# The 2 MB stores of the PEER gates, issued by ScalarE on the activations' queue in place of SyncE

**Trace summary.** One profiled execution on the slowest core, in us unless ns is written; L12 is line 12 of the kernel. 1 busy time (PEld: TensorE's weight loads), 2 busy tenths in 40 slices (PEclk: granted clock), 3 DMA queues, 4 the chain that ended last, 5 costly groups with the idle time before them and its releaser, 6 DMA issues. The chain is left out here.

```text
span 4036.8 us, 62214 instructions
## 1 busy us (share of the span) xinstructions
PE 3707.5 (92%) x20734; PEld 3237.6 (80%) x20734; DVE 3179.1 (79%) x5860; ACT 2005.9 (50%) x3715; POOL 1218.2 (30%) x969
## 2 busy tenths in 40 slices
PE   7997988999999899999989999688888898899998
PEld 4886877888888788888867777567888888799997
DVE  5997789988876588888885766678977766688887
ACT  3123336888888522222235555334587877233333
POOL 1332213333333344444432222131332222233231
PEclk9998999999999999999999999798999999899999
DMA  5451137999999899999961222223798999999996
GB/s 219 163 162 58 52 115 252 342 356 344 347 345 355 312 400 385 388 384 384 390 250 60 89 90 79 74 84 93 254 312 296 314 306 310 332 374 373 373 373 235
DMA packets 421134, 1052.08 MB, mean 261 GB/s; under 512 B 35908, under 2 KB 180292, under 8 KB 415940
## 3 DMA queue, kind: packets, MB, share of 16 engines
q1 hardware_dynamic: 259648, 539.80, 38.3%
q0 software_dynamic: 119808, 436.26, 29.1%
q10 hardware_dynamic: 41472, 73.42, 5.0%
HBM read 933.97 MB, written 115.34 MB: 260 GB/s over the span
## 5 line engine op out<-in xcount | busy, mean ns | idle before, releaser
L143 ACT ACTIVATE w_hi<-w_raw 128x1024 fp32r<-128x1024 f32 x536 | 568.1, 1060 | 1158.9 <-PE psum L1435 828.2
L175 PE MATMUL psum<-h_hi,w_hi 128*128 128x512 f32 (+1 forms) x2208 | 857.8, 389 | 98.4 <-PEq L758 31.8
L176 PE MATMUL psum<-h_lo,w_hi 128*128 128x512 f32 (+1 forms) x2208 | 827.7, 375 | 0.0
L177 PE MATMUL psum<-h_hi,w_lo 128*128 128x512 f32 (+1 forms) x2208 | 824.6, 373 | 0.0
L1433 PE MATMUL psum<-a_hie,w_hi 128*128 128x512 f32 (+1 forms) x2048 | 739.0, 361 | 44.8 <-DVE a_loe L1522 44.8
L1286 POOL DMA_INDIRECT u_rowsg<-in_peer_u_rows,expert_idx x416 | 462.7, 1112 | 1051.4 <-DVE u_rowsg L1017 922.0
L154 DVE TENSOR_TENSOR w_lo<-w_raw,w_hi 128x1024 fp32r<-128x1024 f32 x424 | 519.0, 1224 | 325.3 <-ACT w_hi L143 304.0
L1435 PE MATMUL psum<-a_hie,w_lo 128*128 128x512 f32 (+1 forms) x2048 | 731.7, 357 | 0.0
L1434 PE MATMUL psum<-a_loe,w_hi 128*128 128x512 f32 (+1 forms) x2048 | 731.4, 357 | 0.0
L1414 POOL DMA_INDIRECT v_rowse<-in_peer_v,expert_idx x416 | 452.5, 1088 | 752.4 <-DVE row_sume L1531 739.5
L154 POOL TENSOR_TENSOR w_lo<-w_raw,w_hi 128x1024 fp32r<-128x1024 f32 x116 | 295.1, 2544 | 914.5 <-ACT w_hi L143 914.5
(11 more groups left out here) (287 smaller groups left out, 5580.0 us busy)
## 6 DMA issues: line engine op xcount, KB each, us to landing
w_raw<-in_peer_u SPq DMA_DIRECT2D x256, 512.0 KB, 5.9
w_raw<-in_peer_v SPq DMA_DIRECT2D x256, 512.0 KB, 5.8
gates<-stageg SPq DMA_DIRECT2D x27, 2048.0 KB, 16.5
acts<-act_gg ACTq DMA_DIRECT2D x128, 256.0 KB, 6.1
gte<-gates SPq DMA_DIRECT2D x32, 1024.0 KB, 8.4
act_fe<-acts SPq DMA_DIRECT2D x128, 256.0 KB, 6.6
ada_rows<-in_ada_rows SPq DMA_DIRECT2D x48, 512.0 KB, 3.8
acts<-act_gg ACTq DMA_DIRECT2D x128, 176.0 KB, 4.7
```

The source lines that it names most:

```text
L143: act.activation(self.weights(s)[0], self.raw[:, slot, :], ACT.Copy).then_inc(self.hi_done, 1)
L175: pe.matmul(out, wh, hi[:, k], start=(k == 0), stop=False)
L176: pe.matmul(out, wh, lo[:, k], start=False, stop=False)
L177: last = pe.matmul(out, wl, hi[:, k], start=False, stop=(k == KC - 1))
```

**Timings so far.**

| what | value |
|---|---|
| time, median of 3 runs | 4036.46 us (4035.6 to 4038.33) |
| time of the profiled execution | 4038.56 us |
| its span | 4036.8 us |
| busy: PE, PEld, DVE, ACT, POOL | 3707.5, 3237.6, 3179.1, 2005.9, 1218.2 us |
| layer 0, 815 to 1100 us: PE and ACT busy | 285.00 and 242.53 of 285.00 us; DMA share 0.98, 349 GB/s |
| layer 1, 2900 to 3430 us: PE and ACT busy | 471.37 and 426.31 of 530.00 us; DMA share 0.91, 306 GB/s |
| stores of gates, whole kernel | 27 of 2048.0 KB by SyncE, first at 697.2, last at 3431.3 us |
| store of gates, issue to landing | 9.4 / 16.5 / 22.5 us (least, median, most) |

**Reference program.**

```python
def peer_ffn(h, w_q, keys, u_tab, v_tab):
    q = (h @ w_q).astype(jnp.float32).reshape(bn, t, PEER_HEADS, 2, PEER_HALF)
    s = jnp.einsum('bthcd,hckd->bthck', q, keys.astype(jnp.float32))
    s_top, i_top = lax.top_k(s, PEER_TOPK)
    ...
    best_s, pos = lax.top_k(cand_s, PEER_TOPK)
    idx = jnp.take_along_axis(cand_i, pos, axis=-1)
    gates = jax.nn.softmax(best_s, axis=-1)
    ...
    def experts(args):
        hh, ii, gg = args
        pre = jnp.einsum('ced,cd->ce', jnp.take(u_tab, ii, axis=0), hh)
        act = jax.nn.gelu(pre.astype(jnp.float32), approximate=False).astype(hh.dtype)
        return jnp.einsum('ce,ced->cd', act * gg, jnp.take(v_tab, ii, axis=0))
```

**Patch.** The store of a half of `stage` is issued by ScalarE right behind the copy of the half's last group, once that copy is done, and so on the queue on which ScalarE issues the spills of the activations. SyncE no longer issues it, and no longer waits for that copy. What waits for a store's landing stays as it was.

```diff
@@ store_group(g), ScalarE
                     act.activation(stage[:, s % 2, :, 4 * x:4 * x + 4],
                                    t.psum[:, 4 + g % 2, :].rearrange("p (t j) -> p j t", j=NKEYS),
                                    ACT.Copy).then_inc(g_cp, 1)
+                    if x == STAGE_G - 1:
+                        act.wait_ge(g_cp, g + 1)
+                        act.dma_start(g_dram[:, :, s].rearrange("g i x -> i g x"), stage[:, s % 2].rearrange(
+                            "p (g j) t -> p g (j t)", j=QUAD)).then_inc(stored[s % 2], 16)
@@ SyncE
-                def store(g):
-                    s = g // STAGE_G
-                    sp.wait_ge(g_cp, g + 1)
-                    sp.dma_start(g_dram[:, :, s].rearrange("g i x -> i g x"),
-                                 stage[:, s % 2].rearrange("p (g j) t -> p g (j t)", j=QUAD)).then_inc(stored[s % 2], 16)
                 for p in range(END):
                     if p % KC == 0:
                         load(p // KC + RAW)
...
-                    g = group_at.get(p - 4, 0)
-                    if g % STAGE_G == STAGE_G - 1:
-                        store(g)
-                if at(groups - 1) + 4 >= END:
-                    store(groups - 1)
```

**Outcome.** Slower: a run takes 3.5% more time than it did.

The changed kernel takes 4179.93 us (median of 4 runs, 4176.08 to 4181.76) against 4036.66 us before (4 runs, 4035.6 to 4038.33): 1.0353 times as long, 95% interval 1.0337 to 1.0369. The prediction was 3996 us.

The account below looks back on a forecast made before the run. The prediction took ScalarE to set the pace in the second layer's gates stage: 53.6 us of load waits saved, less 5.4 for issuing stores and 8 for late spills, gives 40 us less, 3996 us, range 3978 to 4024.

Parts of the forecast that it names:

- The waits for loads would go: Second layer's gates stage: with the store off SyncE's queue, nearly all of ScalarE's 53.6 us of weight-load waits would go.
- The price of the next issue: ScalarE's issue of the spill following each store: the forecast gave it no added cost, leaving a spill at 0.54 us.
- The store's own price: Second layer's gates stage: ScalarE waits for its copy and issues the store, 0.54 us each, 5.4 us for ten.
- The first layer would change little: First layer's gates stage: TensorE is busy nearly without a gap, ScalarE has some slack, so sixteen stores should change little.
- Late spills: Second layer: spills behind stores land after 18.9 us, buffers are wanted after 19.4 us; 8 us allowed in all.
- the rival told beside the forecast: Second layer: loads halve the store's rate, ScalarE waits 13.6 us at ten stores; 88 us more, 4124 us; slower 0.07.

**Why the prediction was wrong.**

The prediction was 40 us less; the kernel became 143 us slower (4179.93 against 4036.66 us).

**The main cause.** A store of the gates goes out in 4096 runs of 512 bytes. Behind it, ScalarE's next DMA, the spill of the activations, is issued on the same queue, and that issue holds the engine for 8.1 us by the median of 25, 4.9 us at the least and 11.2 at the most, where a spill's issue otherwise takes 0.34 us. ScalarE, which makes the operands of TensorE's gate matmuls and the high parts of the weights, stands still so long at every store: 128.0 us in fifteen waits in the first layer, 86.5 us in ten in the second. TensorE runs dry behind it: in the first layer it was idle 71.5 us longer. That it is the runs in the queue is shown by two kernels that change only how the store goes out: with the same 2 MB in 128 long runs, in one DMA at the same place, the longest issue of a spill was 0.909 us and the kernel took 3990.45 us (its experts read gates from a tensor filled from outside); in four parts of 1024 runs, a group apart, it took 4005.49 us. That the queue is ScalarE's own is shown by a third: with the spills issued by SyncE, behind the same store of ScalarE, no issue of a spill lasted over 1.413 us, and the kernel took 3957.24 us. The trace of before says the same the other way round: while SyncE's stores were under way, no issue of a spill on ScalarE lasted over 0.374 us. That the issue waits for room in the queue is the reading that fits these runs; how many runs a queue takes before it holds its engine was not measured.

**The waits for loads would go: right.** The prediction held that in the second layer loads behind the store on SyncE's queue cost ScalarE 53.6 us. After the change no load is waited for there; loads land in 4.6 us by the median. Without any store the second layer's gates stage takes 631.3 us against 682.3 before, so about 51 us were to be had, and with the store in long runs 48.9 us of them were.

**The price of the next issue: the step that failed.** The prediction charged ScalarE 0.54 us for each store, what a spill had cost it (5.4 us for ten), and 8 us for spills that land late. The issue of the spill behind a store it left at its old price. The store's own price was right: ScalarE stood idle 0.52 us at one, the issue of 0.39 us within them, and 5.2 us at ten. But the issues of the ten spills behind them cost 86.5 us, which the sum had at nothing: what a spill of 128 runs costs on a queue that is nearly empty is no measure of what it costs behind 4096 runs. The trace of before had the measure, on the other engine: the load that SyncE issued right behind a store. Here is that pair in the timeline of before:

```profile
3141.18 0.40 SPq L1300 DMA_DIRECT2D gates<-stageg  x1
3141.62 8.84 SPq L138 DMA_DIRECT2D w_raw<-in_peer_u  x1
```

and the issue times of SyncE's loads (least/median/most ns), 2900 to 3430 us:

```profile
L138 SPq DMA_DIRECT2D w_raw<-in_peer_u x97: 327/328/9347, 2900.1 to 3422.7; - x97
```

Over both layers 26 loads right behind a store took 6.1 to 14.5 us to issue. SyncE computes nothing, so its 8.84 us were part of the lateness of the loads and looked like waiting for data. The change carried the same hold to an engine that has work to do. The page of the Trainium skill "Perfetto Trace Analysis" (Per-instruction lifecycle, DMA Instruction — HWDGE) says that the profiled time of such a DMA runs from its semaphores being satisfied until the sequencer is free again, a wait for the descriptor generator included, and that the transfer itself isn't in it; the trace agrees on the transfer, as the store's row says 0.39 us where the store took 12.2 us to land, and the 8.61 us of wait stand beside the spill. The same page of the Trainium skill says that the generator is shared by two sequencers; the hold was not shared here, as the issues of 0.34 and 0.33 us on SyncE behind ScalarE's store show.

**The first layer would change little: wrong.** It lost 98.7 us of 137.6. Before the change TensorE was busy there for 682.74 of 686 us, and the prediction counted on ScalarE's slack. The slack took up only a part: ScalarE was held for 128.0 us in fifteen waits, and TensorE was idle 71.5 us longer. The clock added to it. TensorE had run at a granted clock of 1.00, the upper of its levels (2.4 GHz); with the gaps it fell for some microseconds at a time to the lower (1.2 GHz), as from 1122 to 1128 us, where the granted clock was 0.50 about the end of a gap of 7.75 us. The mean was 0.95, and TensorE was busy 27.5 us longer with the same matmuls.

**Late spills, and the rival told beside the forecast: neither came.** The prediction allowed 8 us for spills whose buffer comes free late, and named as the strongest way to a slower kernel a store slowed to 28.2 us by the loads beside it. In the second layer the store landed in 12.8 us by the median, no later than before (14.1). ScalarE waited for no buffer of the spills. The kernel did come out slower, but by another way, and not by that size: the rival had 88 us more in the second layer, which became 39.3 us longer, and nothing in the first, which became 98.7 us longer.

**What the sum becomes.** With the hold in it: in the first layer 98.7 us more; in the second 39.3 us more, which is the 90.3 us that the stores cost there after the change, most of it the hold, less the 51.0 us that they had cost in SyncE's queue, both against a kernel without stores. Together 138 us; the difference of the spans is 137.6.

**What to carry to other kernels.**

Before a DMA is moved to another engine's queue, look in the trace at how long the DMA issued right behind it takes to issue, not at how long it takes itself: a transfer of thousands of short runs holds whichever engine issues the next one on that queue, here 4.9 to 11.2 us on ScalarE and 6.1 to 14.5 us on SyncE behind 4096 runs. Such a transfer belongs on a queue whose engine has nothing to issue behind it, or it is laid out in long runs, or spaced out in parts. An idle engine that hides such a hold is easily read as waiting for data.

**What the runs showed of the hardware that was not expected.**

- The issue of a DMA can take most of the time that a transfer ahead of it needs to land: 0.34 us as a rule, up to 11.19 us on ScalarE behind a store of 4096 runs. The Trainium skill, "DMA: Bandwidth & Descriptors" (Issuing engines are not separate DMA queues), calls the time that an engine spends on initiating a DMA "usually small relative to the DMA itself"; here the issue of one spill took 8.61 of the 11.6 us from its start to its landing, and which engine issued what moved this kernel from 4179.93 to 3957.24 us. The measurement decides.
- The hold ends before the store has landed: at 3158.21 us, where the store issued at 3148.54 landed 12.2 us later, at 3160.74.
- With the spills on SyncE a store of the gates took 24.4 us by the median to land, against 13.3 us after the change, and the kernel was the fastest of all, 25.5 us faster than without a store. Nothing waited for a store but SyncE once, for 1.0 us, and ScalarE no longer issued 128 spills in each layer. In the second layer's gates stage ScalarE's idle time between a GELU and its next split of a weight tile was 61.9 us without a store and 21.8 us here, and the stage took 603.2 us in place of 631.3; the first layer's stage was not shorter (843.6 against 839.4 us). That the moved spills are the reason was not tested by itself.
